# V rows of a gathered expert layer weighed 24 rows behind their dots instead of 32

**Trace summary.** One profiled execution on the slowest core, in us unless ns is written; L12 is line 12 of the kernel. 1 busy time (PEld: TensorE's weight loads), 2 busy tenths in 40 slices (PEclk: granted clock), 3 DMA queues, 4 the chain that ended last, 5 costly groups with the idle time before them and its releaser, 6 DMA issues.

```text
span 1567.9 us, 16266 instructions
## 1 busy us (share of the span) xinstructions
PE 1388.3 (89%) x5099; PEld 911.5 (58%) x5099; DVE 1188.2 (76%) x2476; ACT 280.6 (18%) x618; POOL 685.3 (44%) x578
## 2 busy tenths in 40 slices
PE   2999999989999999999999867799999789999700
PEld 2474677555478888888888756644444334444300
DVE  4640364766899999999998799996776767676688
ACT  2313001012112121212121278800000000000001
POOL 1003200235865454545556610056556565666570
PEclk9999999999999999999999999999999989999955
DMA  9954111458999999999999920089999999999982
GB/s 341 409 191 162 54 41 42 160 205 304 320 322 403 375 382 372 375 376 387 403 407 399 409 100 1 1 319 409 409 409 409 408 409 401 409 402 409 347 303 112
DMA packets 138923, 474.12 MB, mean 302 GB/s; under 512 B 15019, under 2 KB 30933, under 8 KB 134741
## 3 DMA queue, kind: packets, MB, share of 16 engines
q0 software_dynamic: 75648, 274.24, 45.8%
q1 hardware_dynamic: 59334, 194.65, 32.2%
q10 hardware_dynamic: 3856, 4.19, 0.8%
HBM read 464.64 MB, written 8.39 MB: 302 GB/s over the span
## 4 chain that ended last, share of the span: by engine, by line
PE 52%; DMA 19%; DVE 17%; issue 5%; POOL 4%; DVEq 1%; ACT 1%; POOLq 0%; ACTq 0%
DMA rings<-in_peer_v,idx 18%; PE pc L1537 7%; PE pd L1537 7%; PE pa L1537 7%; PE pb L1537 7%; PE pa L1272 7%; DVE yf L1100 5%; DVE temps L1126 4%; POOL rings L501 4%; PE pb L1396 3%; PE pc L1457 3%; PE pa L1457 3%; DVE big L1137 2%; PE pb L1272 2%; DVE big L829 1%
## 5 line engine op out<-in xcount | busy, mean ns | idle before, releaser
L501 POOL DMA_INDIRECT rings<-in_peer_v,idx x256 | 306.0, 1195 | 468.3 <-DVE yf L1100 428.6
L501 POOL DMA_INDIRECT rings<-in_peer_u,idx x256 | 308.5, 1205 | 243.2 <-DVE idx L1011 103.2
L1100 DVE SCALAR_TENSOR_TENSOR yf<-rings,temps,yf 128x1024 f32<-128x1024 f32 x254 | 327.0, 1288 | 85.5 <-DMA rings<-in_peer_v,idx 82.9
L1076 DVE CUSTOM_DVE_ANT_0 rings<-rings,h2f 128x1024 f32<-128x1024 f32 x256 | 317.0, 1242 | 85.7 <-DMA rings<-in_peer_u,idx 83.6
L1565 PE MATMUL pa<-rings,big 128*128 128x512 f32 x256 | 122.3, 600 | 13.8 <-DMA rings<-in_peer_v 13.1
L1565 PE MATMUL pb<-rings,big 128*128 128x512 f32 x256 | 121.2, 596 | 0.0
L1565 PE MATMUL pb<-hT,big 128*128 128x512 f32 x256 | 120.3, 592 | 0.0
L1565 PE MATMUL pa<-hT,big 128*128 128x512 f32 x256 | 120.3, 592 | 0.0
L1272 PE MATMUL pa<-hT,big 128*128 128x256 f32 (+2 forms) x368 | 118.8, 481 | 0.0
L1537 PE MATMUL pc<-hT,rings 128*128 128x256 f32 x512 | 113.1, 379 | 0.0
L1537 PE MATMUL pd<-hT 128*128 128x256 f32 x512 | 113.1, 379 | 0.0
(11 more groups left out here) (227 smaller groups left out, 1630.5 us busy)
## 6 DMA issues: line engine op xcount, KB each, us to landing
rings<-in_peer_ut SPq DMA_DIRECT2D x64, 512.0 KB, 6.8
hT<-in_peer_ut SPq DMA_DIRECT2D x64, 512.0 KB, 6.9
rings<-in_peer_v SPq DMA_DIRECT2D x64, 512.0 KB, 6.8
hT<-in_peer_v SPq DMA_DIRECT2D x64, 512.0 KB, 6.7
big<-in_w_mod SPq DMA_DIRECT2D x24, 1024.0 KB, 10.5
big<-in_w_in SPq DMA_DIRECT2D x12, 1024.0 KB, 6.5
big<-in_wq_tiles SPq DMA_DIRECT2D x8, 1024.0 KB, 7.8
big<-in_w_out SPq DMA_DIRECT2D x1, 4096.0 KB, 16.5
```

Of the source, the lines that this page charges most:

```text
L501: pool.indirect_dma_start(ring, None, table[:, :], bass.IndirectOffsetOnAxis(ap=idx_col, axis=0)).then_inc(landed, 16)
L1076: nc.vector.tensor_tensor_reduce(out=u, in0=u, in1=h2f[:, n % 2, :], scale=1.0, scalar=0.0, op0=ALU.mult, op1=ALU.add, accum_out=dots[:, n ...
L1100: nc.vector.scalar_tensor_tensor(out=y, in0=v, scalar=coef, in1=y, op0=ALU.mult, op1=ALU.add).then_inc(s_vu, 1)
```

**Timings so far.**

| what | before |
|---|---|
| median of 3 runs | 1563.01 us |
| profiled execution, its span | 1569.97 us, 1567.9 us |
| TensorE, VectorE, ScalarE, GpSimd busy | 1388.3, 1188.2, 280.6, 685.3 us |
| indirect gathers of U and of V | 256 each |
| first dot of group 1's second half starts | 368.21 us |
| `dense_weights` starts on VectorE | 905.24 us |
| last dot of a U row starts | 1478.93 us |
| DMA rate in 480 to 520 us, 1100 to 1200 us, 1480 to 1510 us | 398, 409, 306 GB/s |

**Task.**

```python
q = (t @ peer_wq).reshape(ntok, 8, 2, 128)
s = einsum('thpd,hpnd->thpn', q, peer_subkeys)
s1, i1 = top_k(s[:, :, 0], 16); s2, i2 = top_k(s[:, :, 1], 16)
cand = s1[..., :, None] + s2[..., None, :]; cidx = i1 * 128 + i2      # 256 candidates per head
top, pos = top_k(cand, 16); idx = cidx[pos]; gate = softmax(top)
a = gelu(einsum('thkd,td->thk', peer_u[idx], t))                      # 16384 experts, d = 1024
y = einsum('thk,thkd->td', gate * a, peer_v[idx])
x2 = LN(alpha * x1 + (1 + gate2) * y)
```

**Patch.** V rows run 24 rows behind their dots instead of 32. V row 0 is now fetched beside U row 24 (the middle of group 1) and weighed after dot 24. `weights(n)` is made in front of the first weighed row of group n, now the middle of group n + 1. The tail ring begins at row 232 instead of 224; after the last dot 24 V rows are left, 8 of them before `normalise2(0)` and 16 after. ScalarE makes the Gelu of group 0's dots (`bundle(0)`) before it copies the query of head 2. The 256 dots, the 256 V rows and the order of all selections stay.

```diff
--- before.py
+++ after.py
@@ -33,7 +33,7 @@
 RU = 4
 RV = 3
 RS = 4
-LAG = 2
+LAG = 24
 OH = 8
 MV = 6
 DR = 6
@@ -319,7 +319,7 @@
         bundle_after = {2: 9, 3: 33, 4: 57, 5: 81, 6: 102, 7: 123}
 
 
-        TAIL = TOPK * (NF - LAG)
+        TAIL = TOPK * NF - LAG
 
         def v_slot(row):
             if row < TAIL:
@@ -570,16 +570,16 @@
             for k in range(KC):
                 times(wout[:, k, :], wout[:, k, :], gate1).then_inc(s_wg, 1)
 
-            for n in range(NF + LAG):
-                for s in range(TOPK):
-                    for j in load_at.get(TOPK * n + s, []):
-                        load_scores(j)
-                    if n < NF:
-                        gather_u(n, s)
-                    if n >= LAG:
-                        gather_v(n - LAG, s)
-                    if n == 2 and s < 12:
-                        x1(s // 3, s % 3)
+            for row in range(TOPK * NF + LAG):
+                n, s = divmod(row, TOPK)
+                for j in load_at.get(row, []):
+                    load_scores(j)
+                if n < NF:
+                    gather_u(n, s)
+                if row >= LAG:
+                    gather_v(*divmod(row - LAG, TOPK))
+                if n == 2 and s < 12:
+                    x1(s // 3, s % 3)
 
 
         @block.scalar
@@ -771,8 +771,8 @@
             act.dma_start(gate2_d, gate2).then_inc(s_g2p, 16)
             half_query(5, pa, qTs[1][:, :, DT:SEQ])
             dense_scores_copy()
+            bundle(0)
             query_copy(2)
-            bundle(0)
             for h in range(3, HEADS):
                 query_copy(h)
                 scores_copy(h - 1)
@@ -1100,15 +1100,16 @@
                     nc.vector.scalar_tensor_tensor(out=y, in0=v, scalar=coef, in1=y, op0=ALU.mult,
                                                    op1=ALU.add).then_inc(s_vu, 1)
 
-            def group(n):
-
-                if n >= LAG:
-                    weights(n - LAG)
-                for s in range(TOPK):
+            def group(n, first=0, last=TOPK):
+
+                for s in range(first, last):
                     if n < NF:
                         dot(n, s)
-                    if n >= LAG:
-                        weigh(n - LAG, s)
+                    row = TOPK * n + s - LAG
+                    if row >= 0:
+                        if row % TOPK == 0:
+                            weights(row // TOPK)
+                        weigh(row // TOPK, row % TOPK)
                     if s == TOPK // 2:
                         for j in dense_of.get(n - 1, []):
                             dense_gates(j)
@@ -1192,13 +1193,15 @@
             front(3)
             for s in range(12, TOPK):
                 dot(0, s)
-            for n in range(1, NF + LAG):
+            for n in range(1, NF):
                 group(n)
                 if n == LAST_DENSE:
                     dense_weights()
-                if n == NF:
-                    dve.wait_ge(s_tail, 64)
-                    normalise2(0, yf[:, 0, :])
+            group(NF, 0, LAG % TOPK)
+            dve.wait_ge(s_tail, 64)
+            normalise2(0, yf[:, 0, :])
+            group(NF, LAG % TOPK)
+            group(NF + 1, 0, LAG % TOPK)
             finish(0)
             normalise2(1, yf[:, 1, :])
             dve.wait_ge(s_blk, 2 * NKEYS)
```

**Effect.** Run time stayed within half a per cent, down by 0.41%.

The kernel after takes 1561.87 us against 1567.99 us of the kernel before, medians of 20 runs each: ratio 0.9959, 95% interval 0.9948 to 0.9970, faster by about 6.4 us by the ratio. The times of one kernel scatter by some 8 to 10 us, so the medians of few runs say little, and a stretch of one profiled execution is uncertain by 1 to 3 us. The profiled execution has a span of 1561.1 us (1567.9 before) and took 1563.18 us.

A forecast was written before the change was run, and what follows sets the result against it. VectorE ends the kernel and is almost always busy from group 1 to the dense weighting, so a front delay of 7.4 us less 13.4 us of tail gives -6 us: 1557 us, range 1550 to 1565 us.

The forecast's parts named there:

- The tail, forecast 13.4 us: After the last dot: 24 V rows left instead of 32, eight of the slower kind gone, 8 x 1.67 = 13.4 us shorter.
- The front, forecast 7.4 us: Group 1 to the dense weighting: 8 weighings cost 10.3 us plus about 0.6, less 3.5 us hidden, delay about 7.4 us.
- The hiding term: Group 1's second half: of 6.9 us of waits for U rows, half, 3.5 us, hides moved weighings.
- No new wait for the coefficients: Coefficients needed half a group earlier; groups 2 to 7 already wait there for the same ScalarE bundle, so no new wait.
- Nothing new between the dense weighting and the last dot: That stretch keeps 112 dots, 112 weighings and 128 dense blocks; the front's delay is handed on to the end.
- The other side: Group 1: extra gathers slow U rows, each moved row costs 2.5 us, not 0.9; +6.6 us, 1570 us; slower 0.08.

**Why the prediction was right, and where a term was off.**

**The main cause.** The forecast was 1557 us on a base of 1563 us, 6 us faster; measured were 6.4 us (ratio 0.9959, 0.9948 to 0.9970). The level came out 5 us higher, at 1561.87 us, because the base was the median of three runs, and 20 runs of the kernel before gave 1567.99 us. The gain is the difference of two larger terms: fewer V rows after the last dot, minus the same rows weighed in front of the dense weighting. With only the first eight V rows left out, so that the front was as before and the tail as after, the ratio to the kernel before was 0.9919 (0.9902 to 0.9935): the shorter tail alone is worth 12.7 us and the front pays back about 6.3 us (uncertain by some 3), half of it. With the lag alone put back to 32 rows the ratio was 1.0004 (0.9990 to 1.0019), so nothing else in the change brings measurable time.

**The tail, forecast 13.4 us.** It was counted as eight rows of the slower kind, 1.67 us each, since the last 16 rows take 22.1 us in either kernel. The profile shows 31.94 us from the last dot to the first norm before and 16.88 after, 15.1 us less; timed alone it was 12.7 us. The kernel with the lag put back to 32 rows had 29.57 us in that stretch, so some 2 us of the 15.1 are scatter. The term holds.

**The front, forecast 7.4 us: right in sum, wrong in its parts.** I took 10.9 us of work and 3.5 us of waits to hide it. In the profile the front is 8.4 us longer from dot 24 (in the middle of group 1) to the dense weighting, 7.6 us of them between dot 24 and dot 48. There VectorE's idle time fell by 6.4 us, from 15.5 to 9.1 us, nearly twice what I counted on; 4.9 us of it are the waits of group 1's second half, which the term was about (6.9 us for U rows before; 0.3 us for a U row and 1.6 us for a V row after). But its busy time grew by 14.0 us, of which the eight weighings are 9.7 us. The rest, 4.3 us, are instructions that got longer beside GpSimd's eight tensor operations for x1 (scale and shift of a layer norm, 128x1024 each): the mean of the 24 dots of that stretch went from 1456 to 1700 ns (1486 ns in the kernel with the lag put back to 32 rows). In the kernel before, VectorE had more waits on which these operations could fall, as the first did in the main (379.35 us, 2.37 us long, in the wait that ended at 381.01 us). With the x1 operations moved one group ahead, the mean dot of the stretch was 1219 ns, so it is their presence that lengthens the dots; that the filled waits are why more of it struck is read from these rows and not tested alone. The step that failed is the hiding term: 2.9 us more were hidden than I said, and a contention that I had left out took 4.3 us, while the moved work itself was 1.2 us less than counted. That these cancel to within 0.2 us is luck: the forecast of the sum is right, and its working is not.

The Trainium skill ("SBUF — State Buffer", section "Who interferes with whom") says that a VectorE instruction with two SBUF inputs contends with a GpSimd instruction that reads SBUF, and that the ports they share are an exclusive lock. The traces agree for the dot, which reads two tensors: up to 4.0 us beside an operation of 2.4 us, and 1.22 us alone; in the kernel after, the two long dots between 387 and 396 us end 1.1 us behind the GpSimd operation, about the length of a dot. The dot was the one that waited even where its record starts 0.4 us ahead of GpSimd's (392.17 and 392.56 us); as the starts of GpSimd's records are rough, who came first isn't shown.

**No new wait for the coefficients: right for groups 2 to 7, and not argued where it mattered.** The weights of a group are now wanted half a group earlier. In none of the 16 groups does VectorE wait for them, before or after, and its one wait for ScalarE at the gates of the dense part (1.69 us, in group 8) even went away. For group 0 it hung on the moved Gelu, which the prediction passed over: with `bundle(0)` put back behind the query copy, VectorE stood 5.77 us at the weights, dot 24 to dot 48 grew by 6.8 us, and the ratio was 1.0007 (0.9995 to 1.0019). That one line on ScalarE is a condition of the whole gain.

**Nothing new between the dense weighting and the last dot: right.** I had let the delay in front pass whole through this stretch. It took 573.69 us before and 574.16 us after, and 573.7 to 575.8 us in all eight kernels that were profiled.

**The other side.** I had named 20 us for the front as the way to a slower kernel, if each moved row cost 2.5 us. A lag of 28 rows came near to that price in one stretch: dot 24 to dot 48 grew by 7.3 us for four rows, 1.8 us a row, VectorE's idle time fell by only 0.8 us there, and the ratio was 0.9998 (0.9986 to 1.0010). Its first V row was issued at 370.02 us, 4.8 us before VectorE asked for it, with the DMA engines at 311 and then 408 GB/s from 372 to 380 us, and VectorE waited 4.05 us; with a lag of 24 it was issued at 351.92 us, 17.6 us ahead, and lay ready. Fetching the first three V rows early in the kernel with a lag of 28 removed that wait and 2.5 us of the stretch, but its ratio, 0.9988 (0.9975 to 1.0000), can't be told from 0.9998. How much of the difference between the lags of 24 and 28 that explains stays open.

**What to carry to other kernels.**

When work moves from the tail to the front of a long in-order stream, price both ends: here 12.7 us came off the end and 6.3 us were paid in front, where 9.7 us of added work took away only 6.4 us of the engine's 15.5 us of idle time. Idle time of an engine isn't free room: with less of it, another engine's operations may strike more of its instructions, as the 4.3 us of longer instructions here suggest. And half the step can be worth nothing: with a lag of 28 rows the ratio was 0.9998. What the moved work waits for has to move with it, here one Gelu on ScalarE.

**What the runs showed of the hardware.**

- A dot of VectorE over two 128x1024 tensors takes 1.22 us alone and up to 4.0 us beside a GpSimd tensor operation of 2.36 us; even the small operation at L1087 (128x16, 0.23 us) took 3.02 us when it met one. Moving the GpSimd operations by one group moved the long dots with them: the mean of the 24 dots they had stood beside fell from 1700 to 1219 ns.
- The last 16 V rows take 22.11 us (1.38 us each) in both kernels, although their fetches were started at most seven rows ahead: once the ring has filled during the first norm, VectorE and not the fetches sets the pace.
